# The head of the expert loops: first routed product ahead of the shared down product, keys turned inside the shared gate, token parts dealt to ScalarE, a new order of loads

## The chip, the core and the metric

One core of a Trainium2 chip runs the whole program. TensorE (PE) multiplies into PSUM banks, VectorE (DVE) and ScalarE (ACT) read PSUM and write SBUF, GpSimd (POOL) does a few additions, and SyncE (SP) issues the loads of the weights to the DMA engines. Each engine works through its own list in order, and semaphores tie the lists together. The metric is the device time of one execution in microseconds (us).

## What is computed

Two layers of a trunk run for two groups of 128 tokens (a context group and a denoising group, D = 1024). Each layer has a mixer (attention in layer 0, convolution and recurrence in layer 1) and then a mixture of 64 experts, of which each token takes 8, with one shared expert. Only the mixture matters here:

```python
scores = sigmoid(xt @ w_router)
_, idx = top_k(scores + router_bias, 8)
gate = take(scores, idx);  gate = gate / sum(gate) * 2.5
hb = silu(xb @ w_gate[e]) * (xb @ w_up[e])          # for the tokens xb of expert e
y_e = hb @ w_down[e]
routed = sum over the experts of a token of gate * y_e
shared = (silu(xt @ ws_gate) * (xt @ ws_up)) @ ws_down
out = routed + shared
```

All weights are float32: gate, up and down of one expert are 1 MiB each, and each of the 2 x 64 routed experts and the 2 shared ones is loaded once.

## The kernel before

The experts are ranked by how many tokens they have, and a fixed plan (`STEPS`, 28 steps per layer) deals the ranks to steps: a step holds 128 token slots, shared by two experts (T), three (M), one (D) or four (Q). The first steps are T, M, M, T. A number n counts the users of weight slots: 0 is the shared expert, 1 and 2 are the experts of step 0, 3 to 5 those of step 1, 6 to 8 those of step 2, and so on. There are U = 4 slots for gate and up and 4 for down, and user n takes slot n % 4. So user n has to wait for user n - 4 to be done with the slot. Experts 0 and 1 are fixed as users 1 and 2 and loaded early; all later users are known only when the ranking is done (`id_ready`).

The loads come from one list on SP. For a step it reads the expert numbers, issues gate and up of all the step's experts (L507), then their down weights (L510). Gate and up of user 4 wait for the shared gate and up products (`sh_gu`), those of a later user n for the gate and up product of the step of user n - 4 (`gu_done`). The down weights of user 4 wait for the shared down product (`sh_y`), and those of a later n for the down product of the step of user n - 4 (`y_filled`). As SP works in order, a load behind a waiting one waits too.

Before the steps stands the head, with these parts:

- TensorE: `tokens` (transposes the 256 tokens, L1034), `positions` (counts for the ranking, L1042 to L1046), `shared_gate_up` (L1071: the shared gate half, `key_columns`, which turns the ranking's keys (L1051, L1054), the shared up half, `into_ranks`, which sorts into ranks with a permutation (L1063)), `shared_down` (L1080), then the steps. The shared gate product lies in bank MB[1], the up product in MB[2].
- ACT: `tokens` copies the turned tokens to bf16 (part 0 of three bf16 parts whose sum is the float32 value), then the copy of the turned keys (L1404), the sigmoid of the shared gate (L1398).
- DVE: `top8`, `positions` (L1763 on), `rank_experts` (8 rounds of maxima; its last line L1786 gives `id_ready`), `tokens` (for each of four quarters: remainder L1824, part 1 L1826, part 2 L1827; after two quarters `rank_columns` L1792 to L1795, which makes the permutation), then in `experts` `dense_hidden` (two multiplies, L1835 and L1837), `rows_in_ranks`, `columns` for steps 0 and 1 (one-hot matrices), `half_b`, `row_values`.

A step p on TensorE is: `gate_up` (L1127), half of the gather of the next step's tokens (L1115), the combination of the previous step's results (L1159), `turn` (L1136, L1138), the other half of the gather, `down` (L1150). The gather multiplies the three bf16 parts of the tokens with a one-hot matrix. Both halves go through a PSUM bank and are copied to SBUF by ACT (first half, L1410) and DVE (second half, L1858), and `gate_up` needs both. The gather of step 0 stands ahead of the steps.

## Time and profile before

| what | us |
|---|---|
| time, median of 3 runs | 1536.05 (1535.72 to 1536.11) |
| span of the profiled execution, first to last instruction | 1533.1 |
| median less span | 2.95 |
| TensorE matmul busy | 1389.4 (91% of the span) |
| DVE, ACT, POOL busy | 591.3, 326.1, 105.9 |
| loads on SP's queue | 498.03 MB, 82.0% of 16 DMA engines' span |
| chain that ended last | PE 68%, DMA 20%, DVE 5%, ACT 3% |

The page shows one profiled execution; its own device time is not listed beside its span, so the median stands for it. The head of layer 0's expert loop lies at about 240 to 290 us, that of layer 1 at about 999 to 1049 us. The loops end near 748 and 1503 us.

### The profile page before, as it was taken

The numbers are of one execution on the slowest core, as the hardware profiler recorded it, in microseconds if no ns is written. First come the engines' busy times: TensorE is split into PE (matmuls) and PEld (weight loads), VectorE is DVE, ScalarE is ACT, GpSimd is POOL, SyncE is SP. The second block draws the span as 40 slices with busy tenths as digits, with TensorE's granted clock in tenths as the row PEclk, the third lists the DMA queues.
The fourth block names the chain that finished last, engine by engine and source line by source line (L and its number), as shares of the span: only waits on it lengthen the run. The fifth ranks groups of instructions, "written<-read, shape, count | busy, mean of one in ns | idle before, by whom it ended". The sixth has DMA issues, their size and how long they took to land.

```text
span 1533.1 us, 22377 instructions
## 1 busy us (share of the span) xinstructions
PE 1389.4 (91%) x9007; PEld 687.2 (45%) x9065; DVE 591.3 (39%) x1308; ACT 326.1 (21%) x618; POOL 105.9 (7%) x158
## 2 busy tenths in 40 slices
PE   4799798889999999889899988897999999998994
PEld 1345556434444444344444445473454444443441
DVE  1125625323333343333446255353334334333333
ACT  1101422112212122121310334211122122211222
POOL 3400000000000000000221053100000000000002
PEclk9999989999999999999999999999999999999997
DMA  9997653699999999999995445729999999999993
GB/s 323 364 340 250 246 219 138 284 385 419 419 405 418 411 419 419 399 406 382 387 292 187 148 165 179 285 114 371 387 419 417 411 419 404 419 402 411 419 416 125
DMA packets 106247, 514.53 MB, mean 336 GB/s; under 512 B 9577, under 2 KB 10772, under 8 KB 56096
## 3 DMA queue, kind: packets, MB, share of 16 engines
q1 hardware_dynamic: 100112, 498.03, 82.0%
q0 software_dynamic: 6032, 15.06, 3.0%
q8 instruction: 74, 1.21, 0.3%
q14 instruction: 29, 0.24, 0.0%
HBM read 507.68 MB, written 2.24 MB: 333 GB/s over the span
## 4 chain that ended last, share of the span: by engine, by line
PE 68%; DMA 20%; DVE 5%; ACT 3%; issue 2%; SPq 2%; POOL 0%; DVEq 0%; ACTq 0%
PE bank L1127 25%; DMA big<-in_w_up_dram 17%; PE bank L742 10%; PE bank L1150 7%; PE bank L1115 6%; PE bank L1159 5%; PE bank L730 4%; DMA big<-in_w_in_attn_dram 2%; PE bank L1071 2%; PE bank L757 2%; DMA big<-in_w_ada_dram 1%; SPq L507 1%; PE bank L1080 1%; PE bank L710 1%; ACT big L1361 1%
## 5 line engine op out<-in xcount | busy, mean ns | idle before, releaser
L1127 PE MATMUL bank<-big 128*32 128x512 f32 (+2 forms) x2304 | 407.7, 614 | 52.0 <-DMA big<-in_w_up_dram 50.3
L1127 PEld LDWEIGHTS bank<-big 128*32 128x32 f32 (+2 forms) x2304 | 137.4, 128 | 317.0 <-issue 317.0
L1150 PE MATMUL bank<-big 128*32 128x512 f32 (+1 forms) x1152 | 204.4, 597 | 0.0
L742 PE MATMUL bank<-big,hT 128*128 128x512 f32 (+1 forms) x416 | 177.1, 586 | 8.1 <-DMA big<-in_w_in_attn_dram 5.2
L1115 PEld LDWEIGHTS bank<-onehot,big 128*128 128x128 bf16 x2688 | 151.2, 98 | 44.4 <-issue 44.4
L1115 PE MATMUL bank<-onehot,big 128*128 128x128 bf16 x2688 | 168.4, 219 | 0.0
L1422 ACT ACTIVATE big<-bank,sl 128x512 bf16<-128x512 f32 x108 | 74.2, 687 | 348.0 <-PE bank L1150 348.0
L1863 DVE TENSOR_TENSOR big<-big,bank 128x256 f32<-128x256 f32 x56 | 23.6, 421 | 318.7 <-ACT big L1414 318.7
L1159 PE MATMUL bank<-big,back 128*128 128x512 bf16 x594 | 137.3, 379 | 3.1 <-issue 0.3
L1889 DVE SCALAR_TENSOR_TENSOR xn<-bank,sl,big 128x512 f32<-128x512 f32 x108 | 81.1, 751 | 128.1 <-ACT big L1422 128.1
L742 PEld LDWEIGHTS bank<-big,hT 128*128 128x128 f32 x416 | 79.8, 193 | 103.9 <-issue 96.9
L1150 PEld LDWEIGHTS bank<-big 128*32 128x32 f32 (+1 forms) x1152 | 58.7, 124 | 102.3 <-issue 97.1
L1414 ACT ACTIVATE big<-bank 128x256 f32<-128x256 f32 x56 | 21.5, 383 | 341.9 <-PE bank L1127 341.9
L1159 PEld LDWEIGHTS bank<-big,back 128*128 128x128 bf16 x648 | 60.9, 98 | 64.9 <-issue 1.7
L636 POOL TENSOR_TENSOR x<-x,xn 128x512 f32<-128x512 f32 x8 | 9.9, 1258 | 1086.2 <-DVE xn L1927 1086.2
L1871 DVE COPY big<-bank 128x256 f32<-128x256 f32 x56 | 23.8, 425 | 148.5 <-PE bank L1138 148.5
L1894 DVE TENSOR_TENSOR big<-xn,big 128x512 bf16<-128x512 f32 x108 | 74.2, 687 | 5.3
L1426 ACT ACTIVATE big<-xn 128x512 bf16<-128x512 f32 x108 | 67.5, 625 | 16.2 <-DVE xn L1889 16.2
L757 PE MATMUL bank<-big,cT 128*32 128x512 f32 x384 | 49.6, 649 | 19.0 <-DMA big<-in_w_ada_dram 19.0
L730 PE MATMUL bank<-big,hT 128*128 128x512 f32 x128 | 55.8, 594 | 0.0
L1410 ACT ACTIVATE big<-bank 128x512 f32<-128x512 f32 x56 | 33.4, 597 | 76.6 <-PE bank L1115 76.6
L1858 DVE COPY big<-bank 128x512 f32<-128x512 f32 x56 | 38.7, 692 | 20.9 <-PE bank L1115 19.3
(314 smaller groups left out, 1068.4 us busy)
## 6 DMA issues: line engine op xcount, KB each, us to landing
big<-in_w_gate_dram SPq DMA_DIRECT2D x128, 1024.0 KB, 11.5
big<-in_w_up_dram SPq DMA_DIRECT2D x128, 1024.0 KB, 13.7
big<-in_w_down_dram SPq DMA_DIRECT2D x128, 1024.0 KB, 14.1
big<-in_w_ada_dram SPq DMA_DIRECT2D x23, 2048.0 KB, 11.9
big<-in_w_in_rec_dram SPq DMA_DIRECT2D x8, 2048.0 KB, 11.7
big<-in_w_in_attn_dram SPq DMA_DIRECT2D x4, 2048.0 KB, 16.4
big<-in_w_out_attn_dram SPq DMA_DIRECT2D x2, 2048.0 KB, 11.1
big<-in_w_out_rec_dram SPq DMA_DIRECT2D x2, 2048.0 KB, 12.0
```

The costliest lines, as they stand in the source:

```text
L730: mm = pe.matmul(bk[:, :], hT[:, c, g * P:(g + 1) * P], slot(T["out", l, half])[:, c, :], start=(c == 0), stop=(c == KC - 1))
L742: mm = pe.matmul(bk[:, 0:w.shape[2]], hT[:, c, g * P:(g + 1) * P], w[:, c, :], start=(c == 0), stop=(c == KC - 1))
L757: mm = pe.matmul(bk[ROWS * q:ROWS * (q + 1), :], cT[:, c, :], w[:, c, :], start=(c < NT), stop=(c >= KC - NT))
L1115: mm = pe.matmul(bk[:, i * P:(i + 1) * P], xb[:, n // 3, n % 3, c, :], onehot[:, b, n // 3, :], start=(n == 0), stop=(n == 5))
L1127: mm = pe.matmul(gub[r, :], hg[:, b, c, r], gu_slot[RING[l][(n0 + q) % U]][:, :, c, :], start=(c == 0), stop=(c == KC - 1))
L1150: mm = pe.matmul(yb[half][r, :], hsT[:, f, r], d_slot[(n0 + q) % U][:, f, half * 512:(half + 1) * 512], start=(f == 0), stop=(f == 1))
L1159: pe.matmul(acc[2 * g + half][:, :], back[:, g * P:(g + 1) * P], ysp[:, a, half * 512:(half + 1) * 512], start=False, stop=False)
L1422: act.activation(ysp[:, 0, half * 512:(half + 1) * 512], yb[half][:, :], ACT.Copy, scale=sl[:, 1:2]).then_inc(y1_ready, 1)
L1426: act.activation(ysp[:, 1, half * 512:(half + 1) * 512], rem[:, half * 512:(half + 1) * 512], ACT.Copy).then_inc(y2_ready, 1)
L1858: dve.tensor_copy(hg[:, b, 4:8, :], gub[:, :].rearrange("p (c t) -> p c t", c=4)).then_inc(hgb_ev, 1)
L1889: dve.scalar_tensor_tensor(out=rem[:, h], in0=yb[half][:, :], scalar=sl[:, 1:2], in1=ysp[:, 0, h], op0=ALU.mult, op1=ALU.subtract).then_in ...
L1894: ins = dve.tensor_tensor(ysp[:, 2, h], rem[:, h], ysp[:, 1, h], ALU.subtract)
```

## The change

The diff touches four lists.

TensorE: the shared gate half is split into its two columns of 256, and `key_columns` comes between them instead of behind both. The end of the gate half has a semaphore of its own (`sh_g`). `into_ranks` moves ahead of the up half. `shared_down` moves from ahead of the steps into step 0, behind its `gate_up` and half a gather. The first gather also waits for `sh_step` (the first shared multiply, which reads bank MB[1], the bank that the gather writes).

DVE: `tokens` is cut into `remainder` and `last_part`. The first two remainders go ahead of `positions`, `rank_columns` follows `rank_experts` directly, and then come the other two remainders and two last parts. In `experts` the ranks and the one-hot matrix of step 0 come first, then the first shared multiply, the last two last parts, the one-hot matrix of step 1, and the second shared multiply. `row_values` waits for the tokens instead of `sh_y`.

ACT: part 1 of the tokens (four copies from SBUF to bf16) moves from DVE to ACT as `middle_part`, two ahead of the copy of the keys and two behind the shared sigmoid, which waits for `sh_g` instead of `sh_gu`.

SP: the down weights of user 3 are issued directly behind its gate and up, ahead of the wait of user 4.

```diff
--- before.py
+++ after.py
@@ -369,7 +369,8 @@
         rot_ready, nab_ready = sem("rot_ready"), sem("nab_ready")
         negm_ready, exp_ready, o_ready = sem("negm_ready"), sem("exp_ready"), sem("o_ready")
         split_ready, tok_ready, mask_ready = sem("split_ready"), sem("tok_ready"), sem("mask_ready")
-        sh_gu, sh_sg, sh_h, sh_y = (sem(f"sh_{k}") for k in ("gu", "sg", "h", "y"))
+        sh_g, sh_gu, sh_sg, sh_h, sh_y = (sem(f"sh_{k}") for k in ("g", "gu", "sg", "h", "y"))
+        rem_ready, mid_ready = sem("rem_ready"), sem("mid_ready")
         oh_ready, rk_ready = sem("oh_ready"), sem("rk_ready")
         pos_done, key_ready, turned_done, sT_ready = sem("pos_done"), sem("key_ready"), sem("turned_done"), sem("sT_ready")
         perm_ready, srt_done, id_ready = sem("perm_ready"), sem("srt_done"), sem("id_ready")
@@ -542,8 +543,12 @@
                         elif n > U:
                             sp.wait_ge(gu_done, l * NS + OWNER[n - U] + 1)
                         load_gate_up(ring[n % U], of("w_gate", l, ids[q]), of("w_up", l, ids[q]), gu_in[l][n % U])
+                        if n < U:
+                            load_down(n, of("w_down", l, ids[q]), d_in[l][n])
                     for q in range(m):
                         n = n0 + q
+                        if n < U:
+                            continue
                         if n == U:
                             sp.wait_ge(sh_y, l + 1)
                         elif n > U:
@@ -1063,9 +1068,9 @@
                         mm = pe.matmul(GUB[l][:, (2 * g + a) * NE:(2 * g + a + 1) * NE], sT[:, g, a, :], perm, start=True, stop=True)
                 mm.then_inc(srt_done, 1)
 
-            def dense_half(w2, bk):
-
-                for f in range(2):
+            def dense_half(w2, bk, columns=range(2)):
+
+                for f in columns:
                     for c in range(KC):
                         w = w2[:, c, :].rearrange("p (j f) -> p f j", f=2)[:, f, :]
                         mm = pe.matmul(bk[:, f * 256:(f + 1) * 256], w, hT[:, c, :], start=(c == 0), stop=(c == KC - 1))
@@ -1086,10 +1091,11 @@
 
                 drained(pe, J[f"rsum{l}"] + 1)
                 pe.wait_ge(gu_in[l][0], 32)
-                dense_half(gu_slot[FREE[l]][:, 0], MB[l][1])
+                dense_half(gu_slot[FREE[l]][:, 0], MB[l][1], range(1))
                 key_columns(l)
+                dense_half(gu_slot[FREE[l]][:, 0], MB[l][1], range(1, 2)).then_inc(sh_g, 1)
+                into_ranks(l)
                 dense_half(gu_slot[FREE[l]][:, 1], MB[l][2]).then_inc(sh_gu, 1)
-                into_ranks(l)
 
             def shared_down(l):
                 pe.wait_ge(sh_h, l + 1)
@@ -1106,6 +1112,8 @@
                     if half == 0:
                         after(pe, oh_ready, base + p + 1)
                         after(pe, sl_ready, base + p - 1)
+                        if p == 0:
+                            pe.wait_ge(sh_step, l + 1)
                     else:
                         after(pe, h_ready, base + p)
                     bk = (tb, gub)[half]
@@ -1176,6 +1184,7 @@
                     if p:
                         combine(p - 1, range(1) if last else range(G))
                     else:
+                        shared_down(l)
                         pe.wait_ge(rk_ready, l + 1)
                     turn(p, b, last)
                     if last:
@@ -1231,7 +1240,6 @@
                 tokens(l)
                 positions(l)
                 shared_gate_up(l)
-                shared_down(l)
                 experts(l)
 
 
@@ -1394,16 +1402,26 @@
                     act.activation(xb[:, n // 2, 0, 4 * (n % 2):4 * (n % 2) + 4, :].rearrange("p c t -> p (c t)"), bk[:, :],
                                    ACT.Copy).then_inc(split_ready, 1)
 
+            def middle_part(l, n):
+
+                act.wait_ge(rem_ready, 4 * l + n + 1)
+                act.activation(xb[:, n // 2, 1, 4 * (n % 2):4 * (n % 2) + 4, :].rearrange("p c t -> p (c t)"),
+                               split[:, n // 2, (n % 2) * 512:(n % 2) * 512 + 512], ACT.Copy).then_inc(mid_ready, 1)
+
             def dense_sigmoid(s, bk):
                 act.activation(sgd, bk[:, :], ACT.Sigmoid).then_inc(s, 1)
 
             def experts(l):
                 base = l * NS
                 gub, tb, yb = GUB[l], TB[l], YB[l]
+                middle_part(l, 0)
+                middle_part(l, 1)
                 act.wait_ge(turned_done, l + 1)
                 act.activation(sT.rearrange("p g a t -> p (g a t)"), ACC[l][0][0:NE, :], ACT.Copy).then_inc(sT_ready, 1)
-                act.wait_ge(sh_gu, l + 1)
+                act.wait_ge(sh_g, l + 1)
                 dense_sigmoid(sh_sg, MB[l][1])
+                middle_part(l, 2)
+                middle_part(l, 3)
 
                 def half_a(p, b):
                     after(act, hga_filled, base + p + 1)
@@ -1813,21 +1831,24 @@
                 link(dve.tensor_copy(rkg[:, :, :, 2], left))
                 dve.tensor_tensor(rkg[:, :, :, 3], left, rkg[:, :, :, 2], ALU.subtract).then_inc(rk_ready, 1)
 
-            def tokens(l):
-
-                for n in range(4):
-                    g, cc = n // 2, slice(4 * (n % 2), 4 * (n % 2) + 4)
-                    part = [xb[:, g, a, cc, :].rearrange("p c t -> p (c t)") for a in range(3)]
-                    rem = split[:, g, (n % 2) * 512:(n % 2) * 512 + 512]
-                    dve.wait_ge(split_ready, 4 * l + n + 1)
-                    bk = take(dve, J[f"tok{l}"] + n)
-                    dve.tensor_tensor(rem, bk[:, :], part[0], ALU.subtract).then_inc(ev_done, 1)
-                    drained(dve, J[f"tok{l}"] + n)
-                    link(dve.tensor_copy(part[1], rem))
-                    dve.tensor_tensor(part[2], rem, part[1], ALU.subtract).then_inc(tok_ready, 1)
-                    if n == 1:
-                        rank_columns(l)
-                dve.wait_ge(tok_ready, 4 * l + 4)
+            def part_of(n, a):
+                return xb[:, n // 2, a, 4 * (n % 2):4 * (n % 2) + 4, :].rearrange("p c t -> p (c t)")
+
+            def rem_of(n):
+                return split[:, n // 2, (n % 2) * 512:(n % 2) * 512 + 512]
+
+            def remainder(l, n):
+
+                dve.wait_ge(split_ready, 4 * l + n + 1)
+                bk = take(dve, J[f"tok{l}"] + n)
+                dve.tensor_tensor(rem_of(n), bk[:, :], part_of(n, 0), ALU.subtract).then_inc(ev_done, 1)
+                drained(dve, J[f"tok{l}"] + n)
+                dve.sem_inc(rem_ready, 1)
+
+            def last_part(l, n):
+
+                dve.wait_ge(mid_ready, 4 * l + n + 1)
+                dve.tensor_tensor(part_of(n, 2), rem_of(n), part_of(n, 1), ALU.subtract).then_inc(tok_ready, 1)
 
             def dense_hidden(sg, n_sg, step, n_step, done, b0, b1):
 
@@ -1904,12 +1925,18 @@
                     if p + 1 < NS:
                         half_b(p + 1, 1 - p % 2)
 
-                dense_hidden(sh_sg, l + 1, sh_step, l + 1, sh_h, MB[l][1], MB[l][2])
                 rows_in_ranks(l)
                 columns(0)
+                dve.wait_ge(sh_sg, l + 1)
+                dve.tensor_tensor(sgd, sgd, MB[l][1][:, :], ALU.mult).then_inc(sh_step, 1)
+                last_part(l, 2)
+                last_part(l, 3)
                 columns(1)
+                dve.wait_ge(sh_gu, l + 1)
+                dve.wait_ge(sh_step, l + 1)
+                dve.tensor_tensor(hbd, sgd, MB[l][2][:, :], ALU.mult).then_inc(sh_h, 1)
                 half_b(0, 0)
-                dve.wait_ge(sh_y, l + 1)
+                dve.wait_ge(tok_ready, 4 * l + 4)
                 row_values(l)
                 check_counts(l)
                 for p in range(NS):
@@ -2118,9 +2145,15 @@
                             ada_keep(i)
                 add_out(l)
                 top8(l)
+                remainder(l, 0)
+                remainder(l, 1)
                 positions(l)
                 rank_experts(l)
-                tokens(l)
+                rank_columns(l)
+                remainder(l, 2)
+                remainder(l, 3)
+                last_part(l, 0)
+                last_part(l, 1)
                 experts(l)
             norm(8)
             norm(9)
```

## Rows read from the trace of the kernel before

**Rows 1.** The page's slices: mean busy share of the DMA engines, in tenths.
```profile
DMA  9997653699999999999995445729999999999993
```
**Rows 2.** Windows: stretch, length, busy us by engine, granted clock, DMA share, GB/s.
```profile
266.00:280.00 14.00, 13.17 (x107) 7.34 (x106) 3.33 (x11) 0.98 (x2) 0.00 (x0) 1.00 0.01 5
280.00:310.00 30.00, 21.96 (x210) 10.35 (x207) 12.12 (x27) 6.62 (x11) 0.00 (x0) 0.97 1.00 410
...
320.00:334.00 14.00, 13.95 (x116) 6.49 (x116) 6.49 (x14) 3.26 (x6) 0.00 (x0) 1.00 0.87 333
...
280.00:282.00 2.00, 1.22 (x22) 1.07 (x19) 0.81 (x3) 0.60 (x1) 0.00 (x0) 1.00 0.87 287
```
**Rows 3.** Timeline of SP's queue, layer 0: start us, issue us, load.
```profile
252.99 0.37 SPq L507 DMA_DIRECT2D big<-in_w_gate_dram  x1
...
259.13 0.33 SPq L507 DMA_DIRECT2D big<-in_w_gate_dram  x1
...
279.06 0.33 SPq L507 DMA_DIRECT2D big<-in_w_gate_dram  x1
...
286.54 0.33 SPq L510 DMA_DIRECT2D big<-in_w_down_dram  x1
289.19 0.34 SPq L507 DMA_DIRECT2D big<-in_w_gate_dram  x1
```
**Rows 4.** Chain that ended last, head of layer 0: start us, us, what.
```profile
243.64 0.22 PE bank L1043 x2
...
244.53 6.97 PE bank L1071 x32
...
252.05 6.93 PE bank L1071 x32
...
261.16 7.13 PE bank L1080 x16
...
270.97 0.83 issue
271.81 7.10 PE bank L1127 x32
```
**Rows 5.** Timeline of PE, layer 0: start us, us, work, idle time before it and releaser.
```profile
278.83 1.51 PE L1115 MATMUL bank<-onehot,big 128*128 128x128 bf16 x24
281.12 0.41 PE L1136 MATMUL bank<-cst,big 128*128 128x128 f32 x2 [0.78 <-ACT big L1410]
...
282.85 3.65 PE L1150 MATMUL bank<-big 128*64 128x512 f32 x16
...
310.43 9.26 PE L1127 MATMUL bank<-big 128*32 128x512 f32 x64 [6.15 <-DMA big<-in_w_up_dram]
```
**Rows 6.** Timeline of DVE, heads of both layers.
```profile
244.64 0.29 DVE L1763 SCALAR_TENSOR_TENSOR sg<-bank,sel 128x128 f32<-128x128 f32 x1 [1.35 <-PE bank L1046]
...
250.75 0.69 DVE L1824 TENSOR_TENSOR xn<-bank,big 128x512 f32<-128x512 f32 x1
...
254.33 0.23 DVE L1792 TENSOR_SCALAR big<-big,bank 64x36 f32<-64x36 f32 x1
...
1003.36 0.29 DVE L1763 SCALAR_TENSOR_TENSOR sg<-bank,sel 128x128 f32<-128x128 f32 x1 [0.42 <-PE bank L1046]
```
**Rows 7.** Timeline of ACT: a copy from SBUF to bf16.
```profile
287.13 0.62 ACT L1426 ACTIVATE big<-xn 128x512 bf16<-128x512 f32 x1
```
**Rows 8.** Layer 1: two pieces of the chain, then PE's timeline.
```profile
1003.26 6.97 PE bank L1071 x32
...
1041.64 3.58 PE bank L1150 x16
...
1069.05 8.83 PE L1127 MATMUL bank<-big 128*32 128x512 f32 x64 [7.46 <-DMA big<-in_w_up_dram]
```
**Rows 9.** Timeline of PE: two later products behind a wait for weights.
```profile
687.88 9.97 PE L1127 MATMUL bank<-big 128*32 128x512 f32 x64 [3.65 <-DMA big<-in_w_up_dram]
...
1391.57 7.07 PE L1127 MATMUL bank<-big 128*32 128x512 f32 x64 [3.40 <-DMA big<-in_w_up_dram]
```

## The prediction

> **What bounds the kernel now.** I read the page's slices first: in both expert loops the DMA row stands at 9, and falls only around the heads [rows 1]. The windows say the same in numbers: from 280 to 310 us the queue moves 410 GB/s at a share of 1.00, but from 266 to 280, in the head of layer 0, it moves nothing [rows 2]. So a loop costs what its loads cost, from the moment at which the stream starts. TensorE then shows the wait: the third product of the loop (step 2) sits idle 6.15 us in layer 0 and 7.46 us in layer 1 for its weights [rows 5, 8]. The question is thus when the load stream starts, and whether it then runs without a hole. That is read from SP's queue [rows 3]: load 5 (gate and up of the sixth slot user; 0 is the shared expert) is issued at 279.06, when the first routed product gives its slot back. The down load 5 goes at 286.54, when the first down product has emptied its slot, and load 6 only behind it, at 289.19, because SP works in order.
>
> The stream's own law fits one line. Issue at 279.06; in 280 to 282 the share is 0.87, so data start near 280.26, 1.2 us after issue [rows 2, 3]. Step 2 starts at 310.43 [rows 5], some 0.14 after the landing: 30.0 us. In queue order up to there stand four gate/up pairs (5 to 8) and the downs 3 to 6: 12 loads of 1 MiB, 2.50 us each, or 419 GB/s.
>
> **The change part by part.** *TensorE's head, layer 0* [rows 4, 5]. The gate half runs 6.97 from 244.53; one column is 3.49. The key transposes cost 0.55 (251.50 to 252.05) and move between the columns, which is free: second column done at 252.05 as before. Now the eight small matmuls of the rank sort come ahead of the up half instead of behind it. Two of that size take 0.22, so eight take 0.88; their busy time would be an upper bound near 1.1, and I take 0.88 because they stream behind other matmuls. The up half adds 6.93: done at 259.86, where it was 258.98.
>
> Then the hole goes: before, TensorE waited from 258.98 to 261.16 for sigmoid and two multiplies before the shared down product (partly filled by the rank sort). Now the first gather follows at once: 2.68 (between 268.29 and 270.97), then 0.83 for the copy to SBUF, then 7.10 for the product. It ends at 270.47 instead of 278.91, 8.4 us earlier. Behind it: half a gather 1.46 (1.51 busy, overlapped), the moved shared down product 7.13, and 5.38 for turn, gather and down product (281.12 to 286.50). The first down product ends at 284.44, only 2.06 earlier than 286.50. So the two ends move very differently, and which of them the stream hangs on decides the gain.
>
> *DVE and ACT* [rows 6, 7]. Two remainders of 0.69 plus 0.04 for the link, 1.46 together, go ahead of the positions. In layer 0 DVE idles 1.35 there, so ids come 0.1 later; in layer 1 it idles 0.42, so they come 1.05 later. Nothing on the path waits for the ids but load 3, which has some 30 us of cover. The perm columns now follow the ranking at once: 0.6 long, from 250.75+0.1, ready near 251.6, before TensorE asks at 252.05. In layer 1 they are ready near 1009.47+1.1+0.7 = 1011.3 (250.75−244.64 = 6.11 behind 1003.36), while TensorE is there at 1010.78: a new wait of 0.55. Four bf16 copies go to ACT at 0.62 each (an SBUF copy of the same shape; even at twice that the cover below holds). ACT does two while TensorE is in the gate column, two behind the sigmoid, done near 253.9. DVE then has: perm 251.6, two remainders 253.1, two last parts 254.4, ranks and one-hot 255.1, multiply 255.8, two last parts 257.2. The gather wants the tokens at 259.86: 2.6 us of cover in layer 0, 2.3 in layer 1. The second multiply waits for the up half and is done about 0.75 later, 10 us before the shared down product asks. If the cover went, each us late would move both ends by one.
>
> *SP's queue, the crux* [rows 3]. Down 3 is issued right behind load 3 at about 254, when the queue has room: 2.5 us of stream taken out of the full part. Load 4 waits for the up half: 0.9 later, behind a stream that runs until 261.8 anyway: nothing. Load 5 goes at 270.6, 8.4 earlier. But down 4 is queued behind it and waits for the shared down product, which now ends at 279.06 instead of 268.29. Down 5 waits for the first down product at 284.44. Everything behind is held: load 6 could go from 270.5 on by its own slot, yet is issued 2.65 behind down 5. So the DMA runs dry twice, from about 277 to 280.3 and from 283 to 285.7. A wait in SP's order takes the place of the wait on TensorE.
>
> The full stream thus starts with down 5: issue 284.48, data 285.7. From there 8 loads stand before step 2 (down 5, pairs 6 to 8, down 6): 20.0 us, plus 0.15 since load 6 comes 2.65 behind: landing 305.85, step 2 at 306.0 instead of 310.43: **4.4 us in layer 0**.
>
> *Layer 1* [rows 8]. Gate half starts at 1003.26, second column and keys done at 1010.78, the wait to 1011.35, rank sort 0.88, up half 6.93: 1019.16. The same chain of 24.58 (2.68+0.83+7.10+1.46+7.13+5.38) gives the first down product at 1043.74 (before: 1041.64+3.58 = 1045.22). Down 5 at 1043.8, data 1045.0, 20.0 more: step 2 at 1065.15 instead of 1069.05: **3.9 us**. Load 6 leaves no hole there.
>
> *What is late next.* From step 2 on, TensorE, SP and the DMA wait for each other as before, with every time moved by the same amount; TensorE arrives 3.5 us earlier at step 2, less than the stream's 4.4, so it idles 5.2 and 5.05 us instead of 6.15 and 7.46, and the stream still sets the start. Nothing later is tied to a fixed time, so the shift should last to the end. Sum 8.3 us: span 1533.1 − 8.3 = 1524.8. The span stands 2.95 under the median of the three runs, so 1536.05 − 8.3 gives **1527.8 us**.
>
> A sentence on a page: the Trainium skill (DMA: Bandwidth & Descriptors, section Specifications) gives some 358 GB/s as one core's limit of HBM; by it the 8 loads would take 23.4 us, an estimate, and layer 0 would gain only 1.1. The windows show 410 [rows 2], so the measurement decides.
>
> **The unknown size: the clock.** After its idle time in step 2, TensorE was granted the lower level (1.2 instead of 2.4 GHz) for a while: the product took 9.26 and 8.83 instead of 7.10 [rows 5, 8]. The stream paid for it: from 320 to 334 its share is 0.87, so 13% of 14 us, 1.8 us, are lost to late slots [rows 2]. With 5.2 us idle the same can come or not: 3.65 idle had a spell (9.97), 3.40 had none (7.07) [rows 9]. Bounds: a spell that vanishes gives up to 2.2 and 1.7 back; one as long as 9.97 costs 0.7 and 1.1 more. I keep the old size, as the nearest row in idle time is the 6.15 one.
>
> **The rivals.** *B, both early spells vanish.* Then 3.9 more: 1523.9. For it, the shorter idle; against it, spells at 3.65. The Trainium skill (TensorE: Matmul & The Clock Gate, section "HAM oscillation — how this bites in real kernels") says that matmuls start cold again after a DMA wait that is long enough; by that rule spells at 5 us stay, and rows 9 bear it out in one of two.
>
> *C, TensorE's own chain is what counts*: if step 2 moved only with the first down product, the gain is 2.06 + 1.48 = 3.5: 1532.5. Against it: TensorE idles over 6 us there.
>
> *D, nothing lasts*: the loops also have stretches in which TensorE runs without idling and the slots, not the stream, set the pace; if a later hole took all of the shift, the time stays near 1536. Against it: those stretches start from the same chain.
>
> *E, the stream starts in full at load 5*: if the down waits held nothing, 8.4 + 2.5 per layer: about 22 us, 1514. Against it, SP's order.
>
> *F, slower*: the shift moves the short DMA waits later in the loops against the clock's steps, and more of them are followed by a spell. One costs up to 9.97 − 7.07 = 2.9. It takes three extra to eat the gain, and four to end slower: 11.6 − 8.3 = 3.3, 1539.4. The waits that could do it exist (3.40 [rows 9]); against it, as many may vanish.
>
> **How the numbers follow.** A 0.64 (1525 to 1531, the clock's bounds and 1 us for the head), B 0.15, C 0.08, D 0.06, E 0.03, F 0.04. The range 1522.5 to 1532.5 holds A, B and C and leaves out some 0.15. A difference under 0.2%, 3.1 us, can't be told from none. Faster: A, B, E and a part of C, 0.85; within: D and the rest of C, 0.11; slower: F, 0.04.
>
> **What would show it.** In the changed profile: first product's end near 270.5, 8.4 earlier; shared down product behind it near 272 to 279; first down product near 284.4; SP's load 5 near 270.6 but load 6 near 287.1; two holes in the DMA between 277 and 286; step 2 near 306 and 1065. Wrong it would be if tokens come later than the up half (TensorE idle ahead of the first gather), if load 6 is issued much before 287, or if the steps after step 2 are not all moved by about 4.

## The result, and the profile after

The changed kernel takes 1532.17 us (median of 9 executions, 1529.24 to 1535.94), and the kernel before, run beside it on the same chip, 1538.79 us (9 executions, 1535.72 to 1541.34). The ratio is 0.996, with a 95% interval of 0.9946 to 0.9973: faster by 6.2 to 6.6 us. The forecast of 1527.8 us has the sign and misses the time by 4.4 us. 2.7 of these are the level (1538.79 against the 1536.05 from which the forecast was subtracted), 1.7 the sum (8.3 against 6.6). The changed kernel was measured twice more, unchanged, with ratios of 0.9952 and 0.9956; the mean of the three is 0.9956, or 6.8 us, 82% of the forecast sum.

| kernel | median us (executions) | ratio to before, 95% interval |
|---|---|---|
| changed | 1532.17 (9) | 0.9960, 0.9946 to 0.9973 |
| changed, again | 1533.57 (9) | 0.9952, 0.9935 to 0.9969 |
| changed, third time | 1530.40 (12) | 0.9956, 0.9942 to 0.9969 |
| before, on the chips of these runs | 1538.79 (9), 1540.21 (23), 1537.63 (11), 1538.64 (23) | 1 |

The profiled execution of the changed kernel has a span of 1527.1 us and a time of 1529.24. The page's slices, to be held against [rows 1]: the dip at the head of layer 0 (slices 7 and 8) is shallower, the one in layer 1 as well (4, 8 where 2, 9 stood), and the rest differs by one tenth at most.

```profile
DMA  9997754799999999999985445748999999999992
```

The windows of the changed kernel show the two holes that were forecast in layer 0's head, and the full stream behind them. Columns: stretch, length, busy us by engine, granted clock, DMA share, GB/s.

```profile
272.00:278.00 6.00, 6.00 (x18) 2.76 (x16) 0.28 (x1) 0.60 (x1) 0.00 (x0) 1.00 0.86 343
278.00:280.00 2.00, 2.00 (x21) 1.35 (x20) 0.58 (x3) 0.00 (x0) 0.00 (x0) 1.00 0.00 0
280.00:282.00 2.00, 2.00 (x20) 1.05 (x19) 1.85 (x6) 0.00 (x0) 0.00 (x0) 1.00 0.84 279
...
284.00:286.00 2.00, 2.00 (x19) 0.55 (x21) 1.10 (x3) 1.33 (x3) 0.00 (x0) 1.00 0.31 57
286.00:306.00 20.00, 14.68 (x152) 6.69 (x148) 7.63 (x16) 4.01 (x7) 0.00 (x0) 0.97 1.00 404
...
302.00:314.00 12.00, 8.14 (x52) 2.39 (x56) 1.37 (x3) 0.63 (x1) 0.00 (x0) 0.72 1.01 423
```

From 272 to 278 loads run where before nothing moved [rows 2]. Then the share is 0.00, 0.84 and 0.31, and from 286 on 1.00. SP's queue says why; start, issue time, load:

```profile
254.22 0.38 SPq L511 DMA_DIRECT2D big<-in_w_down_dram  x1
260.33 0.33 SPq L508 DMA_DIRECT2D big<-in_w_gate_dram  x1
...
270.92 0.33 SPq L508 DMA_DIRECT2D big<-in_w_gate_dram  x1
...
279.16 5.54 SPq L511 DMA_DIRECT2D big<-in_w_down_dram  x2
286.99 0.34 SPq L508 DMA_DIRECT2D big<-in_w_gate_dram  x1
```

Down 3 goes at 254.22, load 5 at 270.92 (forecast 270.6, before 279.06 [rows 3]). Down 4 waits until 279.16 for the shared down product, down 5 to 284.36 for the first down product, and load 6, behind them, goes at 286.99 (forecast 287.1). The first hole is the wait for down 4, the second that for down 5.

TensorE's timeline, head of layer 0, step 2, step 3 and step 4, and the rank sort of layer 1; start, busy, work, idle time before it:

```profile
244.33 3.68 PE L1076 MATMUL bank<-hT,big 128*128 128x256 f32 x16
...
251.95 1.10 PE L1068 MATMUL bank<-big 64*128 64x64 f32 x8
252.98 7.18 PE L1076 MATMUL bank<-hT,big 128*128 128x256 f32 x32
260.00 2.84 PE L1123 MATMUL bank<-onehot,big 128*128 128x128 bf16 x48
263.67 7.09 PE L1135 MATMUL bank<-big 128*64 128x512 f32 x32 [0.83 <-issue]
...
272.04 7.09 PE L1085 MATMUL bank<-big 128*128 128x512 f32 x16
...
280.67 3.65 PE L1158 MATMUL bank<-big 128*64 128x512 f32 x16
...
305.86 9.88 PE L1135 MATMUL bank<-big 128*32 128x512 f32 x64 [5.32 <-DMA big<-in_w_up_dram]
...
325.33 7.09 PE L1135 MATMUL bank<-big 128*64 128x512 f32 x32 [0.37 <-DMA big<-in_w_up_dram]
...
342.78 7.09 PE L1135 MATMUL bank<-big 128*64 128x512 f32 x32 [1.13 <-DMA big<-in_w_up_dram]
...
1008.32 1.07 PE L1068 MATMUL bank<-big 64*128 64x64 f32 x8 [0.87 <-DVE big L1813]
```

In the kernel before, the first shared gate matmul and step 4 stood here:

```profile
244.37 7.13 PE L1071 MATMUL bank<-hT,big 128*128 128x256 f32 x32
...
345.39 7.09 PE L1127 MATMUL bank<-big 128*64 128x512 f32 x32 [0.24 <-DMA big<-in_w_up_dram]
```

In the changed kernel no idle time stands ahead of the first gather, so the tokens were there in time. Step 2 starts at 305.86 (306.0 was forecast), 4.57 ahead of the 310.43 in [rows 5]. But its product takes 9.88, not 9.26, and step 4, at 342.78, is only 2.61 ahead of the 345.39 of the kernel before. In this execution 1.96 us of the head's 4.57 thus go missing within two steps; by the end of the loop (step 27) it is 3.28. In layer 1 step 2 is 6.89 ahead, at 1062.16, step 4 is still 6.29 ahead, and the span ends 6.0 ahead. DVE's timeline shows the cover: the positions, which the ids come from, start 0.3 later than in [rows 6], the last parts are done at 257.26, 2.7 us ahead of the gather.

```profile
244.94 0.29 DVE L1781 SCALAR_TENSOR_TENSOR sg<-bank,sel 128x128 f32<-128x128 f32 x1
...
255.97 1.29 DVE L1851 TENSOR_TENSOR big<-xn,big 128x512 bf16<-128x512 f32 x2
...
260.20 0.69 DVE L1937 TENSOR_TENSOR big<-big,bank 128x512 f32<-128x512 f32 x1 [2.53 <-PE bank L1076]
```

### The profile page after: what moved, and what is told of

Read it like the earlier page. It is cut to its first block, busy times and chain, and to the rows that moved or that the text cites. A ratio compares the mean times of both kernels' runs of the same rounds, so it can differ in the third digit from the quotient of the medians.

```text
span 1527.1 us, 22444 instructions
## 1 busy us (share of the span) xinstructions
PE 1394.5 (91%) x9065; PEld 687.7 (45%) x9065; DVE 587.7 (38%) x1300; ACT 330.9 (22%) x626; POOL 106.0 (7%) x158
## 4 chain that ended last, share of the span: by engine, by line
PE 68%; DMA 20%; DVE 5%; ACT 3%; issue 2%; SPq 2%; POOL 0%; DVEq 0%; ACTq 0%
PE bank L1135 25%; DMA big<-in_w_up_dram 16%; PE bank L747 11%; PE bank L1158 8%; PE bank L1123 6%; PE bank L1167 5%; PE bank L735 4%; DMA big<-in_w_in_attn_dram 2%; PE bank L762 2%; PE bank L1076 1%; DMA big<-in_w_ada_dram 1%; SPq L508 1%; PE bank L715 1%; PE bank L1085 1%; ACT big L1369 1%
## 5 line engine op out<-in xcount | busy, mean ns | idle before, releaser
L1167 PE MATMUL bank<-big,back 128*128 128x512 bf16 x648 | 149.0, 379 | 0.0
L1432 ACT ACTIVATE big<-bank 128x256 f32<-128x256 f32 x56 | 21.5, 383 | 339.4 <-PE bank L1135 339.4
```

Of the source, the lines that this page charges most:

```text
L1167: pe.matmul(acc[2 * g + half][:, :], back[:, g * P:(g + 1) * P], ysp[:, a, half * 512:(half + 1) * 512], start=False, stop=False)
```

## The experiments

Two theories were tested. **Theory 1, the clock:** what the head gains is partly given back because TensorE, after idling for its weights at step 2, runs the next product at the lower of its two levels (1.2 instead of 2.4 GHz; the granted clock of 302 to 314 is 0.72), gives its slots back late, and the loads behind them come late. Then TensorE kept busy during that wait must give the loss back. **Theory 2, the slots:** the steps behind step 2 are set by the slots and their order whatever the clock, so what is gained in the head meets a fixed pace. Other kernels undo one part of the change, or do one part alone. A useful measure that does not depend on what came earlier is the time from the first matmul of the shared gate to the start of step 2: 66.06 and 65.96 us (layers 0 and 1) before, 61.53 and 62.40 in the changed kernel. It is called "shared gate to step 2" below, and a product at the lower level is called a spell.

**The changed kernel again.**

> The changed kernel once more, unchanged. Theory 1 (the clock): what step 2 wins (4.5 us in layer 0, 3.6 in layer 1) is partly given back behind it, because the spell at the lower clock in step 2's product falls differently in each execution; so step 2 starts at the same place again (61.5 and 62.4 us behind the first shared gate matmul, to 0.3), while step 4 stands 33 to 37 us behind step 2, depending on how long step 2's product took (7.1 to 9.9). Theory 2 (the slots): what is given back is fixed by SP's order and the slots; step 4 stands 36.9 us behind step 2 in layer 0 and 36.3 in layer 1 whatever step 2's product took. Total by both: 4 to 8 us under before.

1533.57 us, ratio 0.9952 (0.9935 to 0.9969); shared gate to step 2 61.61 and 63.47. The profiled execution had a span of 1534.6, longer than that of the kernel before (1533.1), though layer 0's head is as fast as forecast (layer 1's is 1.1 us slower than in the first profile, where 0.3 was allowed): spells at the low level stood also at steps 13, 21 and 24 of layer 1 (8.77, 9.71, 8.77). One execution says little about a gain of 7 us. Step 4 stands 35.29 and 34.99 us behind step 2, not 36.9 and 36.3. That speaks against theory 2 as it was put. But the length of step 2's product alone does not explain it either: it is 9.91 in layer 0, as long as in the first profile, with the gap 1.6 us smaller.

**Step 2's wait filled, first size.** Constant matmuls into the bank that the product then overwrites, 10 in the changed kernel and 12 in the kernel before:

```diff
 def gate_up(p, b):
+    for _ in range({2: 10}.get(p, 0)):
+        pe.matmul(gub[:, :], ident, cst[:, 0:512], start=True, stop=True)
     for q in range(m):
         pe.wait_ge(gu_in[l][(n0 + q) % U], ...)
```

> The changed kernel with ten matmuls of constants (128x512, float32, about 0.45 us each, 4.5 in all) into the free bank ahead of step 2's product, in both layers, so that TensorE is not idle while it waits 5.3 us for weights. They add no load and change no result. Theory 1: step 2's product takes 7.1 us instead of 9.9 and 8.9, its slots come back 1.8 to 2.8 us earlier, and step 4 stands 32.5 to 34 us behind step 2 in both layers; total 3 to 6 us under the changed kernel, near 1525 where before takes 1536. Theory 2: the product is shorter, but step 4 stays 36 to 37 us behind step 2 and the total is that of the changed kernel within 1 us.

> The kernel before with twelve such matmuls ahead of step 2's product, where TensorE waits 6.2 and 7.5 us. Theory 1: step 2's product takes 7.1 us instead of 9.3 and 8.8, step 4 stands 32.5 to 34 us behind step 2 instead of 35.0 and 35.7, total 2 to 5 us under before (ratio 0.997 to 0.9985). Step 2 itself starts 66 us behind the first shared gate matmul as before. Theory 2: total as before, within 1 us.

The first gave 1536.01 us, 0.9963 (0.995 to 0.9977), the second 1542.75, 1.0015 (1.0004 to 1.0026). Both miss, because the fill was sized wrongly. TensorE's timeline of the first:

```profile
302.05 8.85 PE L1132 MATMUL bank<-cst 128*128 128x512 f32 x20
310.83 7.07 PE L1137 MATMUL bank<-big 128*32 128x512 f32 x64
```

Ten matmuls are recorded as 20 and take 8.85 us, 0.885 each, twice what they were sized at. No wait is left: the product starts when the fill ends, at 310.83, 3.7 us behind the 307.12 of the changed kernel on that chip (3.3 when counted from the shared gate). In the kernel before step 2 moved to 316.74. The product itself is 7.07 in place of 9.88, though. The price of a late start hides what the clock is worth, so smaller fills were run.

**Step 2's wait filled, second size:** 5 matmuls in the changed kernel, 6 in the kernel before, otherwise the same edit.

> The changed kernel with five constant matmuls ahead of step 2's product. With ten, one took 0.885 us and not 0.45, so that they ran 8.85 us and made step 2 start 3.7 us late; five take 4.4 us and fit into the wait of 5.3. Theory 1 (the clock's spells set what is given back): step 2 starts where the changed kernel has it (42.2 us behind step 0's product in layer 0), its product takes 7.1 us, step 4 stands 33 to 34.5 us behind it, and the mean total is 2 to 4 us under that of the changed kernel, a ratio to before near 0.993. Theory 2 (slots and SP's order set it): step 4 stays 35 to 37 us behind step 2, ratio as for the changed kernel, 0.995 to 0.996.

> The kernel before with six constant matmuls (0.885 us each, 5.3 in all) ahead of step 2, where it waits 6.2 and 7.5 us: the counterpart of the changed kernel with five. If the clock's spell at step 2 is what both kernels pay, step 2's product takes 7.1 us, step 4 stands 33 to 34.5 us behind it instead of 35.0 and 35.7, and the total is 2 to 4 us under before, ratio 0.9975 to 0.9985. Then the changed kernel with five stands under this one by what its step 2 comes earlier, 8.0 us in both layers together (ratio of about 0.995 between the two), the forecast's sum freed of the spells. If the filling helps the changed kernel alone, this one stays at 1.000.

The changed kernel with 5: 1527.32 us (6 executions), 0.9926 (0.9913 to 0.994). The kernel before with 6: 1535.60 (12 executions), 0.9982 (0.997 to 0.9995). TensorE's timeline of the filled changed kernel:

```profile
299.31 4.56 PE L1132 MATMUL bank<-cst 128*128 128x512 f32 x10
305.14 7.07 PE L1137 MATMUL bank<-big 128*32 128x512 f32 x64 [1.28 <-DMA big<-in_w_up_dram]
...
322.91 7.09 PE L1137 MATMUL bank<-big 128*64 128x512 f32 x32 [1.47 <-DMA big<-in_w_up_dram]
```

and a window of it, to be held against 302 to 314 above (clock 0.72, TensorE busy 8.14):

```profile
302.00:314.00 12.00, 10.67 (x95) 4.56 (x95) 1.33 (x3) 0.69 (x2) 0.00 (x0) 1.00 1.02 421
```

The clock stays at 1.00, the product takes 7.07, and step 4 comes 33.91 us behind step 2 instead of 36.92 (34.30 instead of 36.28 in layer 1). The kernel before, filled, shows the same:

```profile
305.44 5.42 PE L1124 MATMUL bank<-cst 128*128 128x512 f32 x12
311.66 7.07 PE L1129 MATMUL bank<-big 128*32 128x512 f32 x64 [0.81 <-DMA big<-in_w_up_dram]
```

Its step 4 comes 33.61 behind step 2 instead of 34.96 (33.84 instead of 35.68 in layer 1). So theory 2, with step 4 at 36 to 37 whatever the product takes, falls: with the clock held, the steps behind step 2 run at the same pace in both kernels (33.9 and 33.6 in layer 0), and faster than without.

What theory 1 says of the cost is shown. The spell at step 2 costs the changed kernel 0.9956 − 0.9926 = 0.0030, some 4.6 us over both layers (the intervals leave about 2 to 7), and the kernel before 1 − 0.9982 = 0.0018, 2.8 us (about 1 to 5). What the products at step 2 take over 7.07 adds up to much the same: 4.65, 4.12 and 4.06 us over both layers in the three profiles of the changed kernel, 3.95 in that of the kernel before. So a spell costs about what its product takes too long; a further price of the slots that come back late is not shown.

What theory 1 says of the gain, that a part of it is given back, is not shown. Freed of the spell on both sides, the change is worth 0.9926 / 0.9982 = 0.9944, 8.6 us; with both intervals this is 5.8 to 11.4. That holds the forecast's 8.3, but also the 6.8 measured without fills. And in the profiles of these two kernels the shared gate to step 2 is shorter by 3.94 and 2.78, 6.7 us in all, so that 8.6 is rather high.

**Load 6 ahead of the down loads.** SP's list for steps 1 and 2 in another order, as each slot comes free:

```diff
-gu 3, d 3, gu 4, gu 5, d 4, d 5, gu 6, gu 7, gu 8, d 6, d 7, d 8
+gu 3, d 3, gu 4, gu 5, gu 6, d 4, d 5, d 6, gu 7, gu 8, d 7, d 8
```

> The changed kernel with another order of SP's loads for steps 1 and 2: gate and up of user 6 ahead of the down weights of user 4, and the down weights of user 6 right behind those of user 5, ahead of gate and up of users 7 and 8. If SP's order is what holds the stream (the forecast's crux), the two holes of the DMA between 277 and 286 are filled, only loads 7 and 8 (10 us) stand between the end of step 1's product and step 2, and step 2 starts near 58.5 us behind the first shared gate matmul instead of 61.5, with TensorE idle about 2.3 instead of 5.3 us; total 5 to 9 us under the changed kernel. If instead the DMA's rate or TensorE's chain sets step 2, it stays at 61.5 and the total stays.

1529.70 us (6 executions), 0.9931 (0.9915 to 0.9946). SP's queue has load 6 at 275.08 instead of 286.99:

```profile
275.08 0.35 SPq L508 DMA_DIRECT2D big<-in_w_gate_dram  x1
...
280.17 6.01 SPq L511 DMA_DIRECT2D big<-in_w_down_dram  x3
292.54 0.33 SPq L508 DMA_DIRECT2D big<-in_w_gate_dram  x1
```

TensorE, step 2 in layer 0:

```profile
305.45 8.77 PE L1167 MATMUL bank<-big 128*32 128x512 f32 x64 [3.90 <-DMA big<-in_w_up_dram]
```

Shared gate to step 2 is 60.10 and 59.56; 58.5 was expected. Loads 7 and 8 went only at 292.54, 0.2 us after step 1's product had ended and given a slot back, and step 2 starts 12.9 us behind that. The order moves the head by 1.4 us in layer 0. In layer 1 it is 2.8 against the first profile, but 0.9 of this is a wait of TensorE for the permutation ahead of the rank sort (0.87 there), which this execution does not have. The spell stays, after 3.90 us of idle time where 2.3 were expected. By the ratios the kernel is 3.8 us under the changed one, where 5 to 9 were expected. So the down loads do hold load 6, but most of what they hold is held by the slots of loads 7 and 8 next.

**The shared down product back ahead of the steps**, all else as changed:

```diff
-                        shared_down(l)
...
                 shared_gate_up(l)
+                shared_down(l)
                 experts(l)
```

> The changed kernel with the shared down product put back ahead of the steps; all else stays (keys, token parts, down 3 early). If the forecast's law holds (stream starts 1.2 us behind the first load, 2.50 us per load of 1 MiB), load 5 goes out about 34 us behind the first shared gate matmul, 11 loads stand before step 2, and step 2 starts 62.9 us behind that matmul, only 1.4 us later than in the changed kernel (61.5), although step 0's product ends some 8 us later. If TensorE's first product sets step 2, it goes back to about 66.

1533.6 us in one execution (span 1531.5). Shared gate to step 2: 64.2 and 63.95, where 62.9 was expected. TensorE's timeline:

```profile
261.42 7.13 PE L1085 MATMUL bank<-big 128*128 128x512 f32 x16 [0.78 <-DVE big L1937]
...
272.07 7.09 PE L1135 MATMUL bank<-big 128*64 128x512 f32 x32 [0.83 <-issue]
...
309.01 8.57 PE L1135 MATMUL bank<-big 128*32 128x512 f32 x64 [4.45 <-DMA big<-in_w_up_dram]
```

TensorE waits 0.78 us ahead of the shared down product there, and the first routed product, started at 272.07, ends 7.9 us later than in the changed kernel, counted from the shared gate. Of these 7.9 only 2.7 arrive at step 2; the first down product, on which the stream of the changed kernel hangs, ends 2.0 later. So of the 4.5 us in layer 0 the move of the shared down product brings 2.7, of the 3.6 in layer 1 it brings 1.6; all the other edits together bring 1.9 and 2.0. The layer 1 part is rough: this execution lacks the 0.9 us of the permutation's wait, and two other profiles of the changed kernel stand 1.0 us later than the first (63.47 and 63.42).

**Down 3 back behind the wait of user 4**, and **down 3 moved alone** in the kernel before:

```diff
-                        if n < U:
-                            load_down(n, of("w_down", l, ids[q]), d_in[l][n])
```

(the other way round, and with the `continue` of the diff, in the second).

> The changed kernel without the early issue of the down weights of user 3: they go out behind load 5 again. In the changed kernel the DMA is idle behind load 5 until the shared down product is done, so the moved load costs nothing: step 2 stays at 61.5 and 62.4 us behind the first shared gate matmul, to 0.3. If each load taken out of the stream counts in itself, as it does in the kernel before (1.7 and 1.9 us there), step 2 comes that much later, at 63.3.

> The kernel before with one edit: the down weights of user 3 are issued behind its gate and up. By the law 11 loads instead of 12 stand between load 5 and step 2: step 2 starts 63.5 us behind the first shared gate matmul in both layers instead of 66.06 and 65.96, while step 0's product starts where it did (27.4 us). If the queue or the DMA's rate sets step 2 in another way, it stays at 66.

Taken out of the changed kernel (1534.27 us in one execution, span 1532.2), shared gate to step 2 is 62.11 and 61.51: 0.6 lost in layer 0, twice the 0.3 that was allowed for no change (61.5 and 62.4). In layer 1 it is 0.9 less than in the first profile, which is again the permutation's wait, absent here: from the end of the first routed product on it is 35.08 against 35.05, so nothing is lost. Done alone (1532.66 in one execution, span 1530.7), it is 64.35 and 64.08, where 63.5 was expected: 1.7 and 1.9 us gained, not 2.5. Its one execution is 3.6 us below the shortest of the 11 of the kernel before that ran beside it (1536.30), so that this one edit may carry much of the gain by itself; how much, one execution does not tell. SP's queue and step 2 with down 3 late:

```profile
272.24 12.87 SPq L511 DMA_DIRECT2D big<-in_w_down_dram  x3
```

```profile
306.86 9.61 PE L1131 MATMUL bank<-big 128*32 128x512 f32 x64 [5.91 <-DMA big<-in_w_up_dram]
```

With down 3 alone, in the kernel before:

```profile
252.90 0.38 SPq L510 DMA_DIRECT2D big<-in_w_down_dram  x1
...
278.97 6.88 SPq L510 DMA_DIRECT2D big<-in_w_down_dram  x2
```

In the changed kernel the late down 3 goes at 272.24, behind load 5, and loads into the time in which the stream would wait for down 4 anyway: there the edit is nearly free of effect. In the kernel before the stream is full from load 5 on, so it takes a load out of it. The parts do not add up: done alone this edit brings 1.7 us in layer 0, taken out of the whole it costs 0.6, as it fills holes that the other edits leave.

**All long waits filled**, once on the other order of loads and once on the changed kernel's own:

```diff
-range({2: 5}.get(p, 0))
+range({2: 3, 13: 1, 18: 1, 21: 4, 22: 1, 24: 3}.get(p, 0))    # other order
+range({2: 5, 13: 1, 18: 1, 21: 4, 22: 1, 24: 3}.get(p, 0))    # own order
```

> The changed kernel with load 6 ahead of the down loads 4 and 5 (as in the run with that order) and with constant matmuls in the waits for weights that had slow spells: 3 ahead of step 2, 1 of 13, 1 of 18, 4 of 21, 1 of 22, 3 of 24 (0.885 us each; the waits are 3.4 to 3.9, about 2, 1.3 to 2.3, 3.5 to 5, 0 to 2.6, 1.1 to 3.7 us). Theory 1: nearly all products behind a wait take 7.1 us, the scatter of the executions shrinks, and the ratio to before is 0.988 to 0.992. Theory 2: the ratio is that of the order alone, 0.993, or above it where the filling overshoots a wait (step 24 in layer 1, step 22).

> The changed kernel with its own order of loads and constant matmuls in six waits: 5 ahead of step 2, 1 of 13, 1 of 18, 4 of 21, 1 of 22, 3 of 24. If the spells cost, the ratio is 0.990 to 0.992, under the 0.9926 of step 2 alone, and the rest to the 0.9878 of the run that also had the other order of loads (some 3 to 5 us) is what the order of SP's queue holds back in the changed kernel. If the order is worth nothing by itself, the ratio is 0.988.

1519.27 us (5 executions), 0.9878 (0.9861 to 0.9894), and 1519.40 (4 executions), 0.9872 (0.9852 to 0.9893). These are the fastest kernels of the study, ahead of both others. TensorE's timeline of the second, steps 21 and 24 of layer 0:

```profile
621.24 3.70 PE L1132 MATMUL bank<-cst 128*128 128x512 f32 x8
626.03 7.07 PE L1137 MATMUL bank<-big 128*32 128x512 f32 x64 [1.09 <-DMA big<-in_w_up_dram]
...
676.79 2.84 PE L1132 MATMUL bank<-cst 128*128 128x512 f32 x6
680.50 7.07 PE L1137 MATMUL bank<-big 128*32 128x512 f32 x64 [0.86 <-DMA big<-in_w_up_dram]
```

Every gate and up product takes 7.04 to 7.13 us now. The spells cost the changed kernel 0.9956 − 0.9872 = 0.0084, 12.9 us (the intervals leave about 9 to 16): nearly twice what the change gains. The products of its three profiles account for it: what they take over 7.07 in all spells of both layers adds up to 12.4, 14.3 and 13.0 us. The order of loads, of which 3 to 5 us were expected on top, adds nothing that can be measured once the spells are gone, though the intervals would hide up to some 3 us. That the executions would lie closer together without spells is not borne out: they still reach over 5.4 and 4.5 us. Whether the 0.9931 against 0.9956 without fills was the clock's was not taken further.

**The changed kernel a third time**, on the chip of the last fills:

> The changed kernel a third time, on the chip of the runs beside it. If the 8.0 us won at step 2 in both layers last to the end on average, and only the spells scatter single executions, the ratio is 0.9948 with its interval about 0.0015 wide to either side; if a part is given back for good, as the two profiles read first would have it (6.0), it is 0.996.

1530.40 us, 0.9956 (0.9942 to 0.9969). The interval holds both 0.9948, by which nothing is given back, and 0.996, so it does not decide. Its profile has the same head in layer 0 (61.56) and that of the second profile in layer 1 (63.42). Step 4 stands 35.31 us behind step 2, after a product as long as in the first profile, and the spells are there that the fills took away:

```profile
306.15 9.82 PE L1135 MATMUL bank<-big 128*32 128x512 f32 x64 [5.35 <-DMA big<-in_w_up_dram]
...
341.46 7.09 PE L1135 MATMUL bank<-big 128*64 128x512 f32 x32
...
628.31 9.17 PE L1135 MATMUL bank<-big 128*32 128x512 f32 x64 [5.63 <-DMA big<-in_w_up_dram]
...
683.69 8.77 PE L1135 MATMUL bank<-big 128*32 128x512 f32 x64 [3.74 <-DMA big<-in_w_up_dram]
```

A window in the head of its layer 1, with columns as above:

```profile
1050.00:1052.00 2.00, 2.00 (x12) 1.04 (x11) 0.00 (x0) 0.00 (x0) 0.00 (x0) 1.00 1.07 274
```

## Where the prediction failed, and what of it held

Two terms of the forecast failed by their size. The level, 1536.05, was 2.7 us too low: that is most of the 4.4 us by which the time was missed. And of the 8.3 us, layer 1's 3.9 measured 3.56, 2.49 and 2.54 in three profiles. With layer 0's 4.5, the two shared gate to step 2 stretches are 7.4 us shorter on average; the three ratios give 6.8. "Every time moved by the same amount" failed as well, but how much of the gain it takes is less than the ratios can tell.

- **TensorE's head, layer 0: held.** The first product ends near 270.7 (270.47), the first down product at 284.32 (284.44). The rank sort took 1.10, its upper bound.
- **SP's queue: held.** Load 5 at 270.92, load 6 at 286.99, both holes where they were put. From the issue of down 5 to step 2 it took 21.5 us (21.35 plus 0.15 forecast). The count of eight loads is one too many "in queue order", as is the twelve of the kernel before: down 6 is issued behind gate and up of user 8 (293.43 against 292.95). As bytes it comes out: 404 GB/s from 286 to 306 are 7.7 loads of 1 MiB.
- **DVE and ACT: held in effect in layer 0, not quite in layer 1.** Tokens were ready about 257.2 as forecast; the positions started 0.3 later in place of 0.1. In layer 1 they started 1.4 later in place of 1.05, counted from the shared gate, and the new wait for the permutation is 0.87 in place of 0.55.
- **4.4 us in layer 0: held** (4.57 in the profile; 4.53, 4.45 and 4.50 from the shared gate on). **3.9 us in layer 1: over-sized.** Two terms of its sum were too small. The wait for the permutation took 0.87 to 0.92 in the three profiles, in place of 0.55. And "20.0 more" for the loads held only once: from the issue of down 5 to step 2 it took 21.46 us in the first profile, 22.48 and 22.45 in the others, where 21.35 stood. Down 5 is issued at about the same place in all three, but the stream is slower behind it: in the third profile 1050 to 1052 moves 274 GB/s, in the first 324. Why it differs between executions stays open.
- **"Every time moved by the same amount… the shift should last to the end": failed**, and with it "I keep the old size" of the low-clock spell. In layer 0 the product at step 2 takes 9.88, 9.91 and 9.82 in the three profiles, where 9.26 stood, so the spell is longer although the idle time is shorter (5.32, 5.39 and 5.35, against 6.15); in layer 1 it is 8.91, 8.35 and 8.38 against 8.83. Over both layers this is 0.1 to 0.7 us more, within the bounds of 0.7 and 1.1 that were put on it. In the first profile 4.57 at step 2 became 2.61 at step 4; in the second and third the stretch from step 2 to step 4 is only 0.3 longer than before. In layer 1 the later spells stand at other steps in each profile. That the clock costs either kernel time is shown by the fills, which hold the product at 7.07; that it takes a part of the change's gain is not shown (8.6 us of gain without the spell at step 2, 6.8 with it, within the intervals).
- **The level, "The span stands 2.95 under the median of the three runs, so 1536.05 − 8.3": failed.** Three executions within 0.4 us looked like a level. Each later set of the kernel before has a higher median (1537.63 to 1540.21), and 23 executions on one chip reach from 1535.64 to 1544.28: the three were the fast end. Nor is 2.95 a fixed amount: in every execution whose time and span are both listed, it is 1.8 to 2.2 us. What sets an execution's level is open. The times go with the mean granted clock in most sets (correlations of −0.53 to −0.98, but +0.20 in the 11 executions of the kernel before), and the spells of the three profiles of the changed kernel differ by 2 us (12.4 to 14.3). But stretches outside the loops differ too: from step 27 of layer 0 to the shared gate of layer 1, which no edit touches, it is 262.0 us in the first profiles of both kernels and 263.4 to 268.1 in the twelve others.
- **The rivals.** B (both early spells vanish) did not come by itself: idle times of 5.3 us or so all had a spell, as the Trainium skill's rule has it (TensorE: Matmul & The Clock Gate, section "HAM oscillation — how this bites in real kernels": matmuls start cold again after a DMA wait that is long enough). Made by a fill, its gain is real: 4.6 us, where 3.9 stood. C (TensorE's chain alone) gives 1532.5, the time that was measured, by luck: its head would have put step 2 at 308.4, and it stood at 305.86. D (nothing lasts) falls by the three ratios, 0.9952 to 0.9960, whose intervals all end below 0.9975. E falls: the down loads' waits hold the stream, and even the order without that hold brought only 1.4 and 2.8 us to step 2. F gave extra late spells 0.04; six spells stand in the first profile of either kernel and seven in the other two of the changed kernel, and the longest execution of the changed kernel in the second set, 1537.49, is above the shortest of the kernel before. On average it is not slower, so F falls too.
- **The 358 GB/s of the Trainium skill** (DMA: Bandwidth & Descriptors, section Specifications) is again under what one core moved here, 404 from 286 to 306 and 423 from 302 to 314; the measurement decides, and the loads of layer 0 came out at its pace. (The gain of 1.1 us by that figure is 1.0 when the sum is done again.)

## What to carry to other kernels

In a loop bound by its loads, follow the issuing engine's own list: what stands behind a waiting load starts late, and the moment from which the stream is full, not the first load that goes earlier, is what the loop gains. A wait of TensorE for weights costs more than its idle time where the next product then runs at the lower clock; here the price was about what that product took too long, up to 2.9 us each. A few constant matmuls in the wait, sized from a measured row so that some idle time is left, were worth more here than the whole change (0.9872 against 0.9956). Take the level from many executions, and compare gains by ratios on one chip, before a forecast of half a per cent is subtracted from it.

## What had not been expected of the hardware

- A float32 matmul of 128 x 128 with 512 columns is recorded as two and takes 0.885 us (10 of them 8.85); with 5 it was 0.91 (4.56).
- Idle time alone does not tell whether a spell follows. In the changed kernel's layer 1, steps 18 and 21, from TensorE's timeline:

```profile
1331.64 8.77 PE L1135 MATMUL bank<-big 128*32 128x512 f32 x64 [2.30 <-DMA big<-in_w_up_dram]
...
1385.41 7.07 PE L1135 MATMUL bank<-big 128*32 128x512 f32 x64 [3.47 <-DMA big<-in_w_up_dram]
```

2.30 us of idle time is followed by a spell, 3.47 is not; in [rows 9] 3.65 is and 3.40 is not. What else decides is open.
- A longer span goes with a lower mean clock: the profiled execution with the other order and all fills has 0.981 and a span of 1514.8, that of the changed kernel 0.971 and 1527.1. With step 2 alone filled, six executions of the changed kernel lie within 2.0 us (1525.63 to 1527.61), where the three unfilled sets reach over 6.7 to 9.0; as the kernels with all waits filled reach over 4.5 and 5.4 again, this may be chance.
- The permutation's wait in layer 1 comes and goes: 0.87 to 0.92 us in the three profiles of the changed kernel, none in that with the shared down product back or with down 3 late. Why is open.
- Not tried: the order of the remainders and positions on DVE alone, the permutation's wait in layer 1 alone, and all waits filled in the kernel before, which would tell what the change is worth without any spell.
